# Which engine adds the partial sums of squares, and when ScalarE squares, in a two-network fp32 block

## The edit

On ScalarE, the squares of a job now stand ahead of the splitting of weights that the same job lets start. The additions of full-width jobs, and those of the fourth place, go from VectorE to GpSimd, behind GpSimd's own product where there is one. VectorE keeps the additions of 256-token jobs at the first three places.

```diff
@@ add_sums(self, pool, j)
-        if not j.sums_last:
-            pool.tensor_tensor(self.scratch(j)[:, 1, :], y, x, ALU.mult).then_inc(*S["sums_product"].one)
-
-    def added_by_dve(self, j):
-        return j.sums and not j.sums[4]
+        dst = self.scratch(j)
+        parts = slice(0, 1 if j.sums_last else 3)
+        if not j.sums_last:
+            pool.tensor_tensor(dst[:, 1, :], y, x, ALU.mult).then_inc(*S["sums_product"].one)
+            pool.wait_ge(S["sums_product"].sem, S["sums_product"].at(S["sums_product"].sent))
+            if self.halves_added_by_dve(j):
+                return
+        pool.wait_ge(S["sums_added"].sem, S["sums_added"].at(j.sum_nth))
+        pool.tensor_tensor(acc[:, parts, :], acc[:, parts, :], dst[:, parts, :], ALU.add).then_inc(*S["sums_added"].one)
+
+    def halves_added_by_dve(self, j):
+        return j.sums and not j.sums[4] and not j.sums_last and j.n < LX
@@ add_half(self, dve, j)
-        parts = slice(0, 1 if j.sums_last else 3)
-        if j.sums_last:
-            dve.wait_ge(S["sums_act"].sem, S["sums_act"].at(j.sum_nth + 1))
-        else:
-            products = sum(1 for o in self.jobs[:j.at + 1] if o.sums and not o.sums[4] and not o.sums_last)
-            dve.wait_ge(S["sums_product"].sem, S["sums_product"].at(products))
+        products = sum(1 for o in self.jobs[:j.at + 1] if o.sums and not o.sums[4] and not o.sums_last)
+        dve.wait_ge(S["sums_product"].sem, S["sums_product"].at(products))
         dve.wait_ge(S["sums_added"].sem, S["sums_added"].at(j.sum_nth))
-        dve.tensor_tensor(acc[:, parts, :], acc[:, parts, :], self.scratch(j)[:, parts, :], ALU.add)\
-            .then_inc(*S["sums_added"].one)
+        dve.tensor_tensor(acc[:, :, :], acc[:, :, :], self.scratch(j)[:, :, :], ALU.add).then_inc(*S["sums_added"].one)
@@ scalar(self, act)
+            if j.sums:
+                self.square_sums(act, j)
             while u < len(self.units) and self.freed(u) <= j.at:
                 self.high(act, u)
                 u += 1
-            if j.sums:
-                self.square_sums(act, j)
             yield j.at
@@ vector(self, dve)
-            halves = [j] if self.added_by_dve(j) else []
+            halves = [j] if self.halves_added_by_dve(j) else []
```

## What the kernel has to compute

```python
def second_block(x, c, positions, ada_w, ada_b, norm_g, ...):
    h = x
    for layer in range(DEPTH):                       # DEPTH = 2
        ...
        y = hgrn2_mixer(u, ...) if layer == 0 else dilated_attention_mixer(u, ...)
        h = h + (1.0 + g1) * rms_norm_2(y, norm_g[layer, 1])
        u = rms_norm_2(h, norm_g[layer, 2]) * (1.0 + sc2) + sh2
        y = swiglu_ffn(u, ffn_w_in[layer], ffn_w_out[layer])
        h = h + (1.0 + g2) * rms_norm_2(y, norm_g[layer, 3])
    return h
```

## The kernel as it stood

| | before |
|---|---|
| median of 3 runs | 3529.76 us (3528.03 to 3530.35) |
| profiled execution, its own time | 3529.76 us |
| span of its trace | 3528.0 us |
| TensorE (PE) busy | 3314.0 us, 94% |
| VectorE (DVE) busy | 2016.1 us, 57% |
| ScalarE (ACT) busy | 1364.9 us, 39% |
| GpSimd (POOL) busy | 50.9 us, 1% |
| granted TensorE clock | 0.971 |
| last addition of the kernel (L477, 256 elements), on VectorE | 0.43 us, from 3512.12 us |
| table load of ScalarE beside it | 1.28 us, from 3512.10 us |

### One profiled run, no edit

The page is one execution under the profiler, slowest core; times in us unless marked ns, Lnnn a source line. Parts: engine busy times, 40 slices in busy tenths (PEclk is TensorE's granted clock), DMA queues, the critical chain, the costliest instruction groups (busy, mean ns, idle before and its releaser), DMA issues.

```text
span 3528.0 us, 42571 instructions
## 1 busy us (share of the span) xinstructions
PE 3314.0 (94%) x17578; PEld 2733.0 (77%) x17578; DVE 2016.1 (57%) x2827; ACT 1364.9 (39%) x1987; POOL 50.9 (1%) x59
## 2 busy tenths in 40 slices
PE   7898988999999999899989999999799999889998
PEld 3685566888888755888877888888788888788887
DVE  6677665777555476465556666333655554563334
ACT  3323445231234246533355556222623333372223
POOL 0000000000000000000000000000100000010000
PEclk8999999999999999999999999999999999999998
DMA  4541022445443220265532222222143233223221
GB/s 173 170 133 54 13 78 66 155 149 158 154 159 129 79 81 13 88 203 185 179 90 60 72 72 84 96 96 87 52 100 88 68 90 83 58 78 101 96 93 51
DMA packets 374831, 356.11 MB, mean 101 GB/s; under 512 B 73407, under 2 KB 320494, under 8 KB 373231
## 3 DMA queue, kind: packets, MB, share of 16 engines
q1 hardware_dynamic: 374419, 353.32, 32.6%
q10 hardware_dynamic: 220, 0.07, 0.0%
HBM read 345.50 MB, written 4.72 MB: 99 GB/s over the span
## 4 chain that ended last, share of the span: by engine, by line
PE 48%; DVE 5%; ACT 5%; issue 1%; POOL 0%; DMA 0%; SPq 0%; POOLq 0%; ACTq 0%; DVEq 0%
PE ps L403 43%; PE ps L2707 1%; ACT second_w_hi L501 1%; PE ps L2728 1%; DVE r_st L2590 1%; ACT second_scr L702 1%; DVE sums L477 1%; PE ps L2717 1%; DVE second_w_lo L560 1%; DVE x_res L887 1%; DVE second_scr L885 0%; POOL sq L462 0%; PE ps L2730 0%; ACT second_y L449 0%; ACT sq L448 0%
## 5 line engine op out<-in xcount | busy, mean ns | idle before, releaser
L403 PE MATMUL ps<-second_h_hi,second_w_hi 128*128 128x512 f32 (+1 forms) x2216 | 823.3, 372 | 48.8 <-DVE second_h_lo L913 20.4
L403 PE MATMUL ps<-second_h_hi,second_w_lo 128*128 128x512 f32 (+1 forms) x2216 | 809.6, 365 | 0.0
L403 PE MATMUL ps<-second_h_lo,second_w_hi 128*128 128x512 f32 (+1 forms) x2216 | 809.0, 365 | 0.0
L560 DVE TENSOR_TENSOR second_w_lo<-ring,second_w_hi 128x2048 fp32r<-128x2048 f32 (+2 forms) x176 | 374.8, 2130 | 451.3 <-ACT second_w_hi L501 451.3
L403 PEld LDWEIGHTS ps<-second_h_hi,second_w_hi 128*128 128x128 f32 x2216 | 427.9, 193 | 115.1 <-issue 33.0
L403 PEld LDWEIGHTS ps<-second_h_hi,second_w_lo 128*128 128x128 f32 x2216 | 427.0, 193 | 65.6
L403 PEld LDWEIGHTS ps<-second_h_lo,second_w_hi 128*128 128x128 f32 x2216 | 428.1, 193 | 61.5
L501 ACT ACTIVATE second_w_hi<-ring 128x2048 fp32r<-128x2048 f32 (+2 forms) x176 | 311.5, 1770 | 286.1 <-PE ps L403 281.1
L403 PE MATMUL ps<-h_mix_hi,w_hi 128*128 128x512 f32 (+3 forms) x776 | 274.1, 353 | 22.1 <-DVE h_mix_lo L729 14.2
L403 PE MATMUL ps<-h_mix_lo,w_hi 128*128 128x512 f32 (+3 forms) x776 | 270.6, 349 | 0.0
L403 PE MATMUL ps<-h_mix_hi,w_lo 128*128 128x512 f32 (+3 forms) x776 | 270.0, 348 | 0.0
(11 more groups left out here) (454 smaller groups left out, 5466.3 us busy)
## 6 DMA issues: line engine op xcount, KB each, us to landing
ring<-in_w_mlp SPq DMA_DIRECT2D x64, 1024.0 KB, 5.3
side_w<-in_ada_w SPq DMA_DIRECT2D x96, 512.0 KB, 4.7
ring<-in_ffn_w_in SPq DMA_DIRECT2D x44, 1024.0 KB, 5.0
side_w<-in_w_mod SPq DMA_DIRECT2D x80, 512.0 KB, 3.8
ring<-in_attn_w_in SPq DMA_DIRECT2D x48, 512.0 KB, 5.2
ring<-in_hgrn_w_in SPq DMA_DIRECT2D x32, 512.0 KB, 5.2
ring<-in_ffn_w_out SPq DMA_DIRECT2D x16, 1024.0 KB, 5.0
ring<-in_w_in SPq DMA_DIRECT2D x14, 1024.0 KB, 5.4
```

Source lines behind the costliest of these rows:

```text
L403: mm = pe.matmul(acc, lhsT, rhs, start=k == 0 and wp == ap, stop=k == j.kt - 1 and wp == 1)
L560: dve.tensor_tensor(unit.place(unit.slot[1]), unit.place(M.ring[:, u % RING, :]), unit.place(unit.slot[0]), ALU.subtract).then_inc(*S.w_lo ...
```

## Timing with the edit

Run time went up by 0.52%.

The changed kernel takes 3547.56 us (median of 4 runs, 3546.71 to 3549.46) against 3528.9 us before: 18.7 us more, a ratio of 1.0052 (95% interval 1.0040 to 1.0063).

The account below looks back on a forecast made before the run. The prediction took the chain of squares, not TensorE, to bound the first-half normalisation. Its terms 2.3 + 2.5 + 3.5 + 0.4 gave 8.7 us more, a little absorbed by slack: 3538 us, between 3530.5 and 3545.

Parts of the forecast that it names:

- four terms, one for each branch end: Added time at the first, second, third and last branch ends: 2.3, 2.5, 3.5 and 0.4 us, together 8.7 us.
- the order was priced only along the chain of sums: First-half normalisation: the chain of squares was taken as the bound, so its delay reaches the end once in each of three stages.
- a credit of 0.8 us: Second branch end: squares no longer wait behind ScalarE's 1.49 us weights' copy, which gives back only 0.8 us.
- a shift by the 1.8 us of squares: Third branch end: weights' copy and subtraction between the first two full-width jobs move back together by 1.8 us.
- The meeting of GpSimd and VectorE: Weights' subtraction on VectorE beside GpSimd's addition: the two take turns, costing another 1 to 2 us.
- The slower addition: Full-width jobs: GpSimd needs 3.5 us for 1536 elements where VectorE took 1.76 us, 1.7 us more.
- The third branch end: Third stage, with a weights' copy and subtraction between the first two full-width jobs: 3 to 5 us more, 3.5 in the sum.

## Looking back

### Why the prediction was wrong

**The direction was right, the size was not.** Forecast were 3538 us, 8.7 us more as the sum of four terms, one for each branch end; measured are 3547.56 us, 18.7 us more, outside the range that ended at 3545. Taking a stretch from one branch end to the next, the terms and what the profiled execution showed are 2.3 us against 5.0, 2.5 against 1.3, 3.5 against 10.3, and 0.4 against 0.4. So the first and above all the third were too small.

**The main cause.** With the squares ahead of the weights' copy on ScalarE, copy and subtraction of the weights come late at the full-width jobs, the jobs of 512 tokens. TensorE's next products need the low part that this subtraction makes, and a PSUM bank from the evacuation that stands behind it on VectorE, and TensorE stands still. This order alone, with all additions left on VectorE, took 3539.6 us against 3530.9 us, 8.7 us of the loss; with the new order kept out of the full-width jobs alone there was no loss (ratio 0.9998, interval 0.9988 to 1.0007). In the changed kernel TensorE stood still for 6.4 us at the first branch end and for 8.2 us in two pieces at the third, until low part and evacuation were there, which ended within 0.6 us of each other; before it stood still at neither place.

**The step that failed: the order was priced only along the chain of sums.** The prediction gave the earlier squares a credit of 0.8 us at the second branch end and took the later copy at the third as a shift by the 1.8 us of squares. It followed only the chain of squares, sums and norm, because TensorE's largest waits before, 4.7 and 8.2 us, were at the end of that chain. It saw that the later copy moves the subtraction of weights and that the next evacuation stands behind it, but priced this only as a delay of the chain. It left out that the products of the next jobs need that low part and that bank. Before, the low part was ready 0.5 us and the bank 0.15 us ahead of the first product at the first branch end. A copy 3.4 us later and a subtraction 3.0 us longer then made a stall of 6.4 us. Part of it came back, as the later wait for the sums fell from 9.1 to 3.5 us while that for the normalised input rose from 2.3 to 5.3 us, and the stretch grew by 5.0 us. At the second branch end TensorE had no such stall, and the order alone cost nothing that one execution shows (0.3 us).

**The meeting of GpSimd and VectorE: right in kind, short in size at two of three places.** The prediction expected the two to take turns and allowed another 1 to 2 us for it. A wide addition (1536 elements) that had started 0.3 us before the subtraction lengthened it from 2.29 to 5.25 us at the first branch end and to 5.26 us at the third, 3.0 us each; at the second the subtraction was first, kept its 1.76 us, and the addition took 5.01 instead of 3.4 us, 1.6 us more. With GpSimd's addition cut from 3.42 to 1.26 us the subtraction fell from 5.25 to 3.09 us, the same 2.16 us, and in both kernels it ended 2.1 to 2.2 us after the addition did. So whichever starts first runs, and the other one waits for its end, with the wait inside its recorded time. This is what the Trainium skill states in "SBUF — State Buffer", section "SBUF: two separate sides": VectorE with two SBUF inputs and a GpSimd instruction that reads SBUF take a shared pair of ports as an exclusive lock for the whole instruction. The trace agrees, 2.16 us for 2.16 us. By that page of the Trainium skill the full length of the addition is the worst case of the meeting, where the forecast took a part of it.

**The slower addition: right.** 3.5 us were forecast for 1536 elements on GpSimd, scaled from 0.74 us for 256 and 1.29 us for 512. It took 3.42 and 3.44 us where it started ahead of the subtraction, and 3.50 to 3.51 us with the old order on ScalarE, where it met no subtraction, against 1.76 us on VectorE. The Trainium skill ("GPSIMD Engine Reference", section "Performance versus the Vector engine") has 1.96 times VectorE's time for an addition of two inputs of 2048 elements; the trace has 1.94 to 1.99 at 1536. Without the new order, 1.7 us in each of three stages and 0.4 us at the end were to cost 5.5 us; such a kernel took 3.5 us more by its medians and 4.9 us by its ratio of 1.0014.

**The third branch end: noticed, but under-sized.** There the weights of two units stand in a row between full-width jobs. Forecast were 3 to 5 us, of which the sum took 3.5; the stretch grew by 10.3 us, and by 6.9 us with the order alone. The link that was missed is the round: the second full-width evacuation waits behind the subtraction of the first unit, and the next squares, copy and subtraction wait behind that evacuation. The second copy began 9.1 us after the first evacuation (3090.13 to 3099.24), where it had been 3.6 us (3085.25 to 3088.87). With VectorE's subtraction placed behind the next evacuation instead, TensorE's stall there fell from 8.2 to 2.9 us, this stretch lost only 2.8 us and the whole kernel 10.3 us. At the first branch end the same edit won nothing: TensorE still waited 6.0 us for the low part.

**What stays open.** By the ratios the two halves of the change cost about 4 us more together than apart, but the intervals of the three times are as wide as that, so only the lengthened subtractions show that they meet, and not what it costs the kernel. How much of the whole loss goes through late weights, how much through late evacuations and how much through late sums was not separated. Nor was the clock: behind the stall at the first branch end TensorE ran at a granted clock of 0.50 until about 2111 us, but the kernel before has such a stretch too, some 12 us later, behind its wait for the sums.

### What to carry to other kernels

Moving work on one in-order queue moves everything that was behind it: before crediting an earlier instruction, follow the one that was passed to its last reader, here copy, subtraction, TensorE, and also to what queues behind that reader's producer, here the evacuations. A resource without a wait in the profile before may have hardly any slack: compare when it was ready with when its reader began, here 2102.26 with 2102.75 us. When a GpSimd instruction may overlap a two-input VectorE instruction in SBUF, add its whole length to the worst case of the VectorE instruction (here 3.42 us of addition made 3.0 us), and look which of the two starts first.

### What was not expected of the hardware

A held-up instruction shows no idle time: the subtraction reads 5.25 us busy for 2.29 us of work, and the addition 5.01 us for 3.42. So VectorE's busy time hides 3.0 us of waiting at each of two branch ends, and the mean of all subtractions of weights hardly shows it (2155 ns after, 2130 before, over 176 instructions); one has to read the single rows beside GpSimd's.
